# Expert matrices in halves, and a scatter between the halves of the last down product

**Profile.** The page is one execution under the profiler, slowest core; times in us unless marked ns, Lnnn a source line. Parts: engine busy times, 40 slices in busy tenths (PEclk is TensorE's granted clock), DMA queues, the critical chain, the costliest instruction groups (busy, mean ns, idle before and its releaser), DMA issues.

```text
span 1170.1 us, 13689 instructions
## 1 busy us (share of the span) xinstructions
PE 1124.5 (96%) x5333; PEld 531.3 (45%) x5333; DVE 326.1 (28%) x792; ACT 179.7 (15%) x351; POOL 34.7 (3%) x39
## 2 busy tenths in 40 slices
PE   8999999999999999999999999999999999999997
PEld 7888887854333333333333333333333333333332
DVE  2999963424021111111211111111111111111111
ACT  2111375122010000100101110110000000000011
POOL 2350000000000000000000000000000000000000
PEclk9999999999899999999999999999999999999999
DMA  9975444679999999999999999999999999999996
GB/s 291 347 222 158 144 153 172 251 289 365 390 402 429 435 430 430 431 430 434 430 431 434 431 435 431 432 430 431 430 434 431 431 432 431 435 431 432 431 423 269
DMA packets 54133, 441.69 MB, mean 377 GB/s; under 512 B 4183, under 2 KB 34137, under 8 KB 37336
## 3 DMA queue, kind: packets, MB, share of 16 engines
q1 hardware_dynamic: 52288, 439.89, 90.8%
q0 software_dynamic: 432, 0.95, 0.4%
q10 hardware_dynamic: 1384, 0.44, 0.2%
HBM read 440.08 MB, written 1.05 MB: 377 GB/s over the span
## 4 chain that ended last, share of the span: by engine, by line
PE 90%; DMA 6%; another core or an unknown queue 2%; ACT 1%; issue 0%; DVE 0%; ACTq 0%; DVEq 0%
PE bank L1448 55%; PE bank L1196 15%; PE bank L1416 5%; PE bank L1401 4%; DMA arena<-in_w_down 4%; PE bank L1312 2%; PE bank L1484 2%; PE bank L1455 1%; PE bank L1408 1%; DMA conv_w_rows_then_biases<-in_conv_w 1%; PE bank L1491 1%; PE bank L1344 1%; PE bank L1219 1%; PE bank L1245 0%
## 5 line engine op out<-in xcount | busy, mean ns | idle before, releaser
L1448 PE MATMUL bank<-arena,x_columns 128*64 128x512 f32 x2080 | 467.9, 594 | 20.5 <-DMA arena<-in_w_up 19.7
L1448 PEld LDWEIGHTS bank<-arena,x_columns 128*64 128x64 f32 x2080 | 149.7, 137 | 293.0 <-issue 271.7
L1448 PE MATMUL bank<-arena,act_columns 128*64 128x512 f32 x992 | 221.6, 599 | 9.7 <-DMA arena<-in_w_down 9.7
L1196 PE MATMUL bank<-arena 128*128 128x256 f32 x928 | 203.5, 380 | 0.6 <-DMA arena<-in_w_in 0.6
L1196 PEld LDWEIGHTS bank<-arena 128*128 128x128 f32 x928 | 175.2, 190 | 26.2 <-issue 1.7
L1448 PEld LDWEIGHTS bank<-arena,act_columns 128*64 128x64 f32 x992 | 77.0, 138 | 151.3 <-issue 151.3
L823 DVE SCALAR_TENSOR_TENSOR arena<-arena x240 | 96.4, 480 | 0.1
L1048 DVE TENSOR_SCALAR bias_selector<-ones_bf,expert_onehot 96x64 bf16<-96x64 bf16 x32 | 7.6, 237 | 272.4 <-PE bank L1408 272.4
L1082 DVE TENSOR_SCALAR gate_clipped<-bank 128x512 f32<-128x512 f32 x32 | 22.1, 692 | 202.7 <-PE bank L1448 202.7
L1086 DVE TENSOR_SCALAR hidden<-bank 128x512 f32<-128x512 f32 x32 | 22.1, 691 | 181.9 <-PE bank L1448 181.9
L1416 PE MATMUL bank<-y_block,scatter 64*128 64x512 f32 x248 | 61.5, 614 | 0.0
(11 more groups left out here) (191 smaller groups left out, 497.3 us busy)
## 6 DMA issues: line engine op xcount, KB each, us to landing
arena<-in_w_up SPq DMA_DIRECT2D x25, 4096.0 KB, 45.4
arena<-in_w_down SPq DMA_DIRECT2D x25, 4096.0 KB, 46.5
arena<-in_w_gate SPq DMA_DIRECT2D x24, 4096.0 KB, 44.2
arena<-in_w_in SPq DMA_DIRECT2D x21, 1024.0 KB, 11.9
arena<-in_w_gate SPq DMA_DIRECT2D x10, 2048.0 KB, 12.9
arena<-in_w_up SPq DMA_DIRECT2D x9, 2048.0 KB, 12.6
arena<-in_w_down SPq DMA_DIRECT2D x8, 2048.0 KB, 16.1
arena<-in_w_down SPq DMA_DIRECT2D x11, 1024.0 KB, 8.1
```

Of the source, the lines that this page charges most:

```text
L1196: last = pe.matmul(bank[n % 3][:, j * T:(j + 1) * T], w[:, c, j * P:(j + 1) * P], src[:, c, :], start=(c == 0), stop=(c == C - 1))
L1448: last = pe.matmul(dst[h * CAP:(h + 1) * CAP, :], lhs(row), cols(rows[:, row, :], h), start=(row == 0), stop=(row == MROWS - 1))
```

**Timings so far.**

| | before |
|---|---|
| time, median of 3 runs | 1169.11 us |
| span of the profiled execution | 1170.1 us |
| TensorE busy | 1124.5 us, 96% |
| VectorE / ScalarE / GpSimd busy | 326.1 / 179.7 / 34.7 us |
| read from HBM | 440.08 MB, 377 GB/s over the span |
| idle of TensorE before gate and up products, ended by a w_up transfer | 19.7 us |
| idle before down products, ended by a w_down transfer | 9.7 us |
| whole matrices, from issue to landing | 44.2 to 46.5 us |
| part of the span behind the start of the final scatter | 8.4 us |

**Computes.**

```python
def expert_block(args):
    xblk, e = args
    g = xblk @ w_gate[e] + b_gate[e]
    u = xblk @ w_up[e] + b_up[e]
    g = jnp.minimum(g, SWIGLU_LIMIT)
    u = jnp.clip(u, -SWIGLU_LIMIT, SWIGLU_LIMIT)
    a = (u + 1.0) * (g * jax.nn.sigmoid(SWIGLU_ALPHA * g))
    return a @ w_down[e] + b_down[e]
...
y = jnp.zeros((N, D), jnp.float32).at[row_tok].add(yb.astype(jnp.float32) * row_w[:, None])
...
x = x + moe_ffn(rms_norm(x, g_ffn), ...)
return rms_norm(x, g_final)
```

**Change tried.** The matrices of the loop (18 to 89) come in two transfers each, of rows 0 to 3 and 4 to 7, each with its own wait for its half of the buffer and its own semaphore. Matrices 90 to 93 come in halves, 94 in four parts, and 95 in five. TensorE waits at rows 0 and 4 of a looped matrix, where it waited at row 0. In the last round the first half of the down product of expert 31 is ahead of the scatter of expert 30, which now has all 256 tokens in one place, and the second half follows it.

```diff
-WHOLES = range(3 * PAIRS, NM - 4)
+LOOPED = range(3 * PAIRS, NM // PAIRS * PAIRS - PAIRS)
...
-ROW_PARTS[NM - 1] = [(0, 4), (4, 6), (6, 7), (7, 8)]
+ROW_PARTS[NM - 2] = [(0, 2), (2, 4), (4, 6), (6, 8)]
+ROW_PARTS[NM - 1] = [(0, 2), (2, 4), (4, 6), (6, 7), (7, 8)]
...
 def parts_of(n):
-    return ROW_PARTS.get(n, [(0, MROWS)] if n in WHOLES else [(0, EROWS), (EROWS, MROWS)])
+    return ROW_PARTS.get(n, [(0, EROWS), (EROWS, MROWS)])
...
-            for n in range(PAIRS, WHOLES[0]):
+            for n in range(PAIRS, LOOPED[0]):
                 for lo, hi in parts_of(n):
                     refill(n, lo, hi)
-            with sp.Fori(LOOP0, (WHOLES[-1] + 1) // PAIRS) as cycle:
+            with sp.Fori(LOOP0, len(LOOPED) // PAIRS + LOOP0) as cycle:
                 for i in range(PAIRS):
                     b, j = divmod(i + 1, 3)
-                    sp.wait_ge(piece_done, cycle * (PAIRS * EW) + (FRONT + EW * (i - PAIRS) + EW))
-                    load(i, 0, MROWS, rows_full[i, 0], cycle * ROUNDS + (b if j < 2 else b - 1), j)
-            for n in range((WHOLES[-1] + 1) // PAIRS * PAIRS, NM):
+                    for half in range(EW):
+                        sp.wait_ge(piece_done, cycle * (PAIRS * EW) + (FRONT + EW * (i - PAIRS) + half + 1))
+                        load(i, half * EROWS, (half + 1) * EROWS, rows_full[i, half * EROWS],
+                             cycle * ROUNDS + (b if j < 2 else b - 1), j)
+            for n in range(LOOPED[-1] + 1, NM):
                 for lo, hi in parts_of(n):
                     refill(n, lo, hi)
...
             down_product(b - 1, NM - 2, dst=G, halves=(1,))
+            down_product(b, NM - 1, halves=(0,), columns=act_late)
             pe.wait_ge(yb_out, b)
-            scatter((0,), swT_late, y_late)
-            down_product(b, NM - 1, columns=act_late)
-            scatter((1,), swT_late, y_late)
+            scatter(range(TT), swT_late, y_late)
+            down_product(b, NM - 1, halves=(1,), columns=act_late)
```

**Estimate beforehand.** The weight stream, not TensorE, was taken as the bound: 0 us in the loop, at most 1.3 us gained at the end, less about 1 us for smaller parts, net 0.3 to 0.4, gave 1168.7 us, range 1165.3 to 1172.0.

**After the run.** New time over old: 1.0049, so close to no change.

| | before | after |
|---|---|---|
| median of 12 runs | 1170.72 us | 1178.51 us |
| lowest and highest | 1167.16 to 1175.88 us | 1173.36 to 1181.23 us |
| span of the profiled execution | 1170.1 us | 1177.4 us |
| ratio of the times, 95% interval | | 1.0049 [1.0031, 1.0067] |

The kernel became slower by 0.5%, 5.7 us of 1171.

The account below looks back on a forecast made before the run.

Parts of the forecast that it names:

- What bounds the kernel: Where the change acts: the weight stream, not TensorE, sets the time, with DMA engines full from the first expert rounds.
- TensorE's earlier starts and the earlier refills: In the loop: starting half a matrix earlier and freeing buffers earlier brings 0 us, since the queue is already full.
- The step that failed: In the loop's stream: halves and wholes move at the same rate, 433 and 434 GB/s, so halving costs nothing.
- The prediction's own rival: Whole stream: many more transfers slow it by 1% over 750 us, giving about 1177 us; slower by over 1% had 0.04.
- slower by over 1%: Whole kernel: the outcome of a time more than 1% longer than before, given a chance of 0.04.
- within 1%: Whole kernel: the outcome of a time at most 1% from the one before, given a chance of 0.93.
- The end: Last products and scatters: the only place of gain, net 0.3 to 0.4 us.
- an earlier start of the last product: At the end: the last matrix's first half is in near 1152.2, so work ends at 1160.3, at most 1.3 us gained.
- smaller parts: End of the stream: 6.3 MB more in small parts at 397 GB/s cost about 1 us.
- The copy that no scatter covers any longer: After the last half product: copying the last result adds 0.85 us before the final scatter.

**Why the prediction was wrong.**

The forecast was 1168.7 us, no measurable change. The kernel is slower by 0.49% [0.31, 0.67], 5.7 us.

**The main cause** is the length of the packets. A whole matrix moves as one packet of 32 KB for each partition; a half has packets of 16 KB, and so twice as many. In this kernel's stream an added packet cost a DMA engine about 10 ns. With 8 more packets per engine and matrix and 74 matrices that were whole before, 8 x 74 x 9.9 ns = 5.9 us. Those engines are full through the loop (busy share 1.00 to 1.01), so all of it lies on the path. It shows as 299.85 MB moved between 400 and 1100 us instead of 302.13. Packets of 16 KB in whole transfers, with the waits of before, cost the same (ratio 1.0065 [1.0029, 1.0101]; that kernel multiplies other rows of the matrices with the activations, in the same number of matmuls); twice as many transfers with packets of 32 KB, split into even and odd partitions, cost nothing (0.9991 [0.9970, 1.0011]); quarters, with 24 more packets per engine and matrix, cost 1.54% [1.17, 1.90], 18 us, where 24 x 74 x 9.6 ns is 17 us. With the loop in halves and the end as before the loss is whole (1.0091 [1.0060, 1.0122]).

**What bounds the kernel: right.** The prediction said that the weight stream bounds the loop, and that TensorE's earlier starts and the earlier refills bring nothing there. Halves stand 42 to 45 us in the queue (wholes stood 44 to 46.5), and between 1000 and 1030 us TensorE is busy 27.6 of 30 us, where it was 27.5.

**The step that failed** is "The stretch of 380 to 390 us is fed by halves and the later one by wholes, at the same rate, so halving costs the stream nothing either." It compared 433 GB/s, of one window of 10 us, with 434, of one of 30 us. Neighbouring windows of 10 us fed by halves in the kernel before read 423 to 437, so one of them can't show a difference of 0.8%, and that is all it takes: the loop streams for over 700 us, and 0.8% of it is the whole result. The trace of before held a hint in longer windows: 428 GB/s over 345 to 395 us, fed by halves, and 432 over 400 to 1100 us, fed by wholes; but 400 to 450 us read 429, so even 50 us leave a doubt. In place of a cost of nothing for halving the runs showed 428 GB/s for 432, 5.5 us. The prediction's own rival, a stream slower by 1% from many more transfers, named the right place, and priced it at 1177 us, but gave it at most the 4% of "slower by over 1%", and for another cause: the size of the packets, and not the number of transfers, is what matters. The chance of 0.93 for "within 1%" does cover the measured 0.49%, but only the end was counted in it: the range stopped at 1172.0 us.

A rule of the Trainium skill would have led to the same miss: "DMA: Bandwidth & Descriptors", section "Rules for kernel authors", asks for 128 partitions and at least 1 MiB per DMA for the highest bandwidth. The quarters keep to that, at 1 MB on 128 partitions, and moved 422 GB/s where whole matrices moved 432. The measurement decides: at a full queue the packet's length still counts above that size. The same page says, in "Anatomy of one DMA — SWDGE (gpsimd) path", that the semaphore write on this chip is next to free. It says so of transfers issued by GpSimd; here, from SyncE's queue, the even and odd transfers agree, with twice the small packets and 172.79 MB where there were 172.74.

**The end: right that it is small, but the sum came out by luck.** The prediction counted 0.3 to 0.4 us gained: at most 1.3 us from an earlier start of the last product, less about 1 us for 6.3 MB in smaller parts. Measured, from the arrival of matrix 94's last rows to the final scatter, it is 13.03 us where it was 13.47; with the end changed alone, the last 32.43 us up to the final scatter became 32.16. Both terms were too large. An earlier start could win little, since in the kernel before TensorE waited only 0.21 us for matrix 94's second half and for no transfer from there on. The smaller parts cost less: 24 more packets per engine at some 10 ns are an estimated 0.2 us, not 1. That term went by 397 GB/s in a window of 2 us (6.3 MB at 397 in place of 434 GB/s are 1.35 us, not 1, which would have left no gain); in the kernel after such windows read 426 and 387. The copy that no scatter covers any longer was put at 0.85 us, a number that no row shows; it shows as a wait of 0.70 us, as long as the wait for such a copy before (0.69). In time, the kernel with the end changed alone took 1171.57 us against 1168.2 (1.0014 [0.9981, 1.0048]), too rough to show 0.4 us.

The new end may be worth more beside a loop in parts, where TensorE does wait for the last matrices. With quarters in the loop and the old end the same stretch, from matrix 94's last rows to the final scatter, took 13.91 us at the full clock, against the 13.03 of the kernel after. With halves in the loop and the old end it took 15.07, with a half product of 5.35 us at the lower clock. These are single executions. In the times, the kernel after (ratio 1.0049) and the one with halves and the old end (1.0091) differ by the end alone, but their intervals overlap; so this stays open.

**The spread.** Both kernels' times fall into two groups, and the mean granted clock of TensorE tells them apart. Medians, in us:

| mean granted clock | before | after | difference |
|---|---|---|---|
| 0.998 to 0.999 | 1168.2 (9 executions) | 1173.7 (4) | 5.5 |
| 0.994 to 0.997 | 1173.3 (11) | 1179.5 (8) | 6.2 |

(For the kernel before these are 20 further executions, taken beside the other kernels; the clocks of the 12 in the result are not recorded.) Within each group the loss is what the packets cost, 5.9 us. The medians of the result differ by more, 7.8 us, since eight of the twelve executions of the kernel after had the lower clock, while the twelve times of the kernel before lie six and six on either side of a gap between 1169.5 and 1171.9. The lower clock goes with 5 to 6 us more. In the seven profiles that bear on this, the four with a mean of 0.993 to 0.995 (before, after, the loop in halves alone, whole transfers in packets of 16 KB) show TensorE at its lower level for 7 to 10 us around 275 or 315 us, in code that the change doesn't touch, and the three at 0.998 and above (the end alone, even and odd, quarters) show no such fall. Why it falls in one execution and not in another was not tried.

**What to carry to other kernels.**

Where a stream bounds the kernel for its whole length, price a change of the transfers' shape by the length of the run that each partition gets, and read the rate over hundreds of microseconds: 0.8% is invisible in 10 us and decides the sign here. Splitting a transfer for an earlier wait can pay only where somebody waits for its first half; in the middle of a full queue it paid nothing here and cost packets, so cut finely only where TensorE waits for the part, and keep the longest runs elsewhere. If a transfer must be cut for the sake of its semaphore, a cut that leaves each partition's run whole was free here when it went by even and odd partitions, and made the kernel 1.65 times as long when it went by the lower and the upper 64. And where times fall into two groups, compare within a group.

**What the runs showed of the hardware.**

- Each added packet cost about 10 ns on its DMA engine, the same from 32 to 16 KB (9.5 to 9.9 ns) and from 32 to 8 KB (9.6 ns), on loads of 4 MB, 2 MB and 1 MB in a queue that is never empty.
- A transfer more, with its 16 small packets, cost nothing that can be seen: 172.79 MB against 172.74 MB in 400 us.
- Transfers of partitions 0 to 63 and 64 to 127 by turns ran at 210 GB/s, in packets of 2.5 us; even and odd partitions by turns ran at 432 GB/s, in packets of 1.22 us. Both transfers of a matrix were issued together, in a queue that was never empty, and the rate was half all the same.
- Executions with a mean granted clock of 0.994 to 0.997 took 5 to 6 us longer than those at 0.998 and above; their profiles show TensorE at half its clock for 7 to 10 us of 1170, in code that other executions ran at the full clock.
